# Parking the residual in four transfers and moving the first head loads, in a hybrid decoder step on Trainium2

**Profiler page.** One profiled execution on the slowest core, in us unless ns is written; L12 is line 12 of the kernel. 1 busy time (PEld: TensorE's weight loads), 2 busy tenths in 40 slices (PEclk: granted clock), 3 DMA queues, 4 the chain that ended last, 5 costly groups with the idle time before them and its releaser, 6 DMA issues.

```text
span 3258.6 us, 63715 instructions
## 1 busy us (share of the span) xinstructions
PE 3142.6 (96%) x29084; PEld 3075.6 (94%) x29084; DVE 1112.8 (34%) x1397; ACT 811.8 (25%) x1003; POOL 1249.1 (38%) x516
## 2 busy tenths in 40 slices
PE   8999999999888799999899999999999999999997
PEld 8999989999877799888799999999999999999997
DVE  6417964435865523112323212111121212111123
ACT  5432122223111323111223212222222212122221
POOL 6864433333200244222244444444444444444442
PEclk9999999999999999999999999999999999999998
DMA  7663424222200223565522222222222222222222
GB/s 270 215 185 92 104 85 131 86 93 92 99 16 3 100 91 131 175 206 193 191 91 91 91 93 96 91 91 91 92 96 92 91 91 92 95 93 91 91 92 79
DMA packets 146205, 357.60 MB, mean 110 GB/s; under 512 B 22928, under 2 KB 73360, under 8 KB 143632
## 3 DMA queue, kind: packets, MB, share of 16 engines
q1 hardware_dynamic: 111488, 317.53, 29.5%
q10 hardware_dynamic: 34448, 35.99, 3.5%
HBM read 332.34 MB, written 21.13 MB: 108 GB/s over the span
## 4 chain that ended last, share of the span: by engine, by line
PE 89%; DVE 7%; DMA 1%; issue 1%; ACT 1%; ACTq 0%; SPq 0%; DVEq 0%
PE gp L1545 80%; DVE work L340 2%; PE gp L941 1%; PE mp L941 1%; PE mp L1335 1%; PE gp L1594 1%; PE mp L1318 1%; DMA work<-in_cache_k 1%; DVE work L1172 1%; PE mp L1366 0%; PE mp L1347 0%; DVE work L1219 0%; DVE work L2017 0%; PE mp L1605 0%; DMA work<-in_cache_v 0%
## 5 line engine op out<-in xcount | busy, mean ns | idle before, releaser
L1525 POOL TENSOR_TENSOR lo<-raw,hi 128x1024 fp32r<-128x1024 f32 x512 | 1248.9, 2443 | 1967.0 <-ACT hi L1677 1946.1
L1545 PE MATMUL gp<-xh,hi 128*128 128x260 f32 x5120 | 1456.3, 284 | 13.2 <-DVE xl L1872 11.8
L1545 PE MATMUL gp<-xh,lo 128*128 128x260 f32 x5120 | 1448.1, 283 | 0.0
L1545 PE MATMUL gp<-xl,hi 128*128 128x260 f32 x5120 | 1443.6, 282 | 0.0
L1677 ACT ACTIVATE hi<-raw 128x1024 fp32r<-128x1024 f32 x516 | 545.9, 1059 | 2072.2 <-PE gp L1545 1974.5
L1545 PEld LDWEIGHTS gp<-xh,hi 128*128 128x128 f32 x5120 | 965.2, 189 | 25.4 <-issue 19.9
L1545 PEld LDWEIGHTS gp<-xl,hi 128*128 128x128 f32 x5120 | 964.3, 188 | 0.7
L1545 PEld LDWEIGHTS gp<-xh,lo 128*128 128x128 f32 x5120 | 964.4, 188 | 0.0
L1545 PE MATMUL gp<-uh,lo 128*128 128x260 f32 x2048 | 578.7, 283 | 0.0
L1545 PE MATMUL gp<-uh,hi 128*128 128x260 f32 x2048 | 578.3, 282 | 0.0
L1545 PE MATMUL gp<-ul,hi 128*128 128x260 f32 x2048 | 576.6, 282 | 0.0
(11 more groups left out here) (332 smaller groups left out, 2073.2 us busy)
## 6 DMA issues: line engine op xcount, KB each, us to landing
raw<-in_w_up SPq DMA_DIRECT2D x128, 512.0 KB, 3.2
raw<-in_w_down SPq DMA_DIRECT2D x128, 512.0 KB, 3.2
raw<-in_w_in SPq DMA_DIRECT2D x100, 512.0 KB, 3.3
raw<-in_w_k SPq DMA_DIRECT2D x32, 512.0 KB, 4.4
raw<-in_w_v SPq DMA_DIRECT2D x32, 512.0 KB, 3.8
raw<-in_w_out SPq DMA_DIRECT2D x32, 512.0 KB, 3.3
raw<-in_w_q SPq DMA_DIRECT2D x32, 512.0 KB, 5.5
work<-in_cache_k SPq DMA_DIRECT2D x32, 512.0 KB, 7.0
```

The lines of the kernel that those rows point to most:

```text
L1525: nc.gpsimd.tensor_tensor(lo[:, s, :], raw[:, s, :], hi[:, s, :].bitcast(F32), ALU.subtract).then_inc(lo_ready, 1)
L1545: last = nc.tensor.matmul(gp[:, par, h, 0:c1 - c0], w, m[:, c0:c1], start=a, stop=b)
```

**Timings so far.**

| what | value |
|---|---|
| time, median of 3 runs (lowest, highest) | 3267.49 us (3262.93, 3269.02) |
| the profiled execution: its own time, its span in the trace | 3260.78 us, 3258.6 us |
| TensorE busy, share of the span | 3142.6 us, 96% |
| share of TensorE in the chain that ended last | 89% |
| granted clock of TensorE, mean | 0.988 |
| transfer that parks X: one of 4160 KB, issue to landing | 13.5 us |
| a w_out unit of 512 KB, issue to landing, median | 3.3 us |
| a piece of cached keys of 512 KB, issue to landing, median | 7.0 us |

**Computes.**

```python
def trunk_layer(x, mk, mv, st, p, pos0):
    y, new_st = token_mixers(rmsnorm(x, p['g_mix']), st, p, pos0)   # ends with concat[...] @ w_out
    x = x + y
    x = x + cross_attention(rmsnorm(x, p['g_xa']), mk, mv, p)
    hm = rmsnorm(x, p['g_mlp'])
    x = x + jnp.square(jax.nn.relu(hm @ p['w_up'])) @ p['w_down']
    return x, new_st

def cross_attention(h, mk, mv, p):
    q = (h @ p['wq_x']).reshape(B, L, XA_HEADS, XA_HD)              # 4 heads of 512
    s = jnp.einsum('blhd,bmhd->bhlm', q, mk) * (XA_HD ** -0.5)      # 256 memory tokens
    pr = jax.nn.softmax(s, axis=-1)
    o = jnp.einsum('bhlm,bmhd->blhd', pr, mv).reshape(B, L, D_MODEL)
    return o @ p['wo_x']
```

**Change tried.** X is parked in four transfers of four tiles each, with a semaphore each, in place of one of 16 tiles. Two are issued in the output projection, ahead of its weight units 16 and 24; the third ahead of w_q unit 0 and the fourth ahead of unit 6, each behind a wait for the eviction of its last tile. The keys and values of heads 0 and 1 are loaded ahead of w_q unit 8, behind waits for the low parts of X, for the sum of squares and for the four transfers. The wait for the first spread queries (s_q), which stood in front of those loads at unit 9, now stands at unit 13, where the first pieces of the samples' cache are loaded.

```diff
+            def spill(c):
+
+                sp.wait_ge(evac, 2 * KT + IN_T + 4 * c + 6)
+                sp.dma_start(xt[:, 4 * c:4 * c + 4, :], X[:, 4 * c:4 * c + 4, :]).then_inc(S(f"x_spilled{c}"), 16)
+
...
                     for s in range(RING):
                         n = i * RING + s
+                        if name == "w_out" and n in (16, 24):
+                            spill(n // 8 - 2)
...
             for w in range(4 * KT):
+                if w == 0:
+                    spill(2)
+                if w == 6:
+                    spill(3)
                 if w == 8:
                     sp.wait_ge(S("xl"), KT + at("xl", "o"))
-                    sp.dma_start(xt, X).then_inc(S("x_spilled"), 16)
-                if w == 9:
                     sp.wait_ge(S("ss"), 3)
-                    sp.wait_ge(S("s_q"), 1)
-                    sp.wait_ge(S("x_spilled"), 16)
+                    for c in range(4):
+                        sp.wait_ge(S(f"x_spilled{c}"), 16)
                     head_load(sp, 0)
                     head_load(sp, 1)
+                if w == 13:
+                    sp.wait_ge(S("s_q"), 1)
```

**After the run.** New time over old: 0.9971, so close to no change.

| what | before | after |
|---|---|---|
| time, median (lowest to highest), 7 runs each | 3266.49 us (3260.54 to 3269.45) | 3253.97 us (3251.65 to 3256.26) |
| the profiled execution: its own time, its span | 3260.78 us, 3258.6 us | 3253.64 us, 3251.5 us |
| TensorE busy | 3142.6 us, 96% | 3143.5 us, 97% |
| granted clock of TensorE, mean | 0.988 | 0.987 |

The ratio after to before is 0.9971, 95% interval [0.9961, 0.9981]: the kernel became faster by about 9.5 us (6.2 to 12.7 us of 3266.5). The two medians of the table lie 12.5 us apart, at the upper end of that interval.

What follows compares the result with a forecast made beforehand. The prediction took TensorE to set the time, busy in nearly all of the span but standing still at head 0's attention for transfers SyncE issued late. Sum: 3267.5 - 8.8 = 3258.7 us, range 3253.5 to 3264.0.

Steps and rivals of the forecast that it cites:

- The sum: From unit 8's end to unit 9, head 0's attention: 16.66 - 7.91 = 8.75 us return, kept to the end; nothing else moves.
- The rival, cached keys that come late: Head 0's first cached keys take 12.2 us from 1325.5; 3.1 us given back, 3261.8 us; chance within 0.2%: 0.24.
- the 7 us that the forecast took: Head 0's first cached keys, issued about 1325 into an empty queue, land near 1333 at their median 7 us.
- The price of the parking transfers: Added 1 MB transfers in the output projection: about 3.4 us of queue time each, nothing on TensorE's path moves.

**Why the prediction was right, and what it left out.**

**The main cause.** The gain comes from when the transfers of attention head 0 are issued. SyncE issues all of them in program order. Before, it met the wait for the spread queries, which of these transfers only the samples' cached pieces need, ahead of the loads of the head's keys and values, and issued nothing from 1292.21 to 1324.95 us. For the first 9 us of this silence X was still being parked (issued at 1288.15 us, 13.5 us to land); the other 23 us are the queries' wait alone. TensorE ended weight unit 8 of the query projection at 1327.73 us and began unit 9 at 1344.39. Between them lie head 0's scores and the first cached keys, which take 7.91 us when their data is there. With the change the same stretch took 7.91 us, in two executions: 8.75 us back. With the head loads moved up and the queries' wait moved down to unit 13, but X parked in one transfer as before, the kernel took 3253.47 us, ratio to before 0.9969 [0.9958, 0.9981]; the change itself has 0.9971 and, run once more, 0.9965, the same within the intervals. With the parking in four transfers alone it took 3262.0 us, ratio 0.9997 [0.9987, 1.0007], and kept 16.05 us of that stretch.

**The sum.** It was forecast that all of 16.66 - 7.91 = 8.75 us would come back and nothing else would move. The two terms were read from two views, the 16.66 from the timeline and the 7.91 from the chain of waits; in one view the difference is 8.82. The stretch gave this to within 0.1 us, and from TensorE's sum of squares, just ahead of it, to the end the two profiles of the change were 9.10 and 8.40 us shorter than that of before, 8.75 in the mean. The ratio 0.9971 of the 3266.49 us before is 9.5 us, and its interval, 6.2 to 12.7 us, holds 8.8. The measured median, 3253.97 us, was 4.7 us below the forecast of 3258.7 us and near the lower end of the range of 3253.5 to 3264.0 us. Of that distance 1.0 us is the kernel before, whose median over seven runs is 3266.49 us and not the 3267.49 of three; the other 3.8 us are the medians' difference of 12.5 us against 8.75. No step of the change explains them: the code ahead of the stage alone differed by 5.1 us between two profiles of the changed kernel. That the time came out inside the range, near its end, owes something to luck; the 8.75 us of the stretch do not.

**What the 8.75 us were made of.** By TensorE's rows before: 4.59 us of waiting for the values; 8.54 - 7.07 = 1.47 us of slower scores, at a granted clock of 0.67 in the window from 1330 to 1335 us; 1.60 + 0.73 = 2.33 us of waiting for cached keys; 0.36 us in overlaps lost where the work broke off and in the pieces between. After, all four are zero. The slow scores are a cost that no list of waits shows: they follow from the standstill. Removing the wait returned them too. The forecast had this right without naming the clock, since it compared whole stretches instead of adding waits. The Trainium skill, on the page "TensorE: Matmul & The Clock Gate", section "What's actually happening", says that TensorE's clock is gated down when the engine is idle and released by activity; by that rule the loss should go with the standstill, and the trace agrees, with 0.67 before and 1.00 after in that window.

**The rival, cached keys that come late.** The strongest way to no gain was that the first cached keys would need 12.2 us from issue to landing, as before, and 3.1 us of the gain would be given back. (The 12.2 us are the second of the two pieces in the chain of waits before, 12.18 us from 1331.59; the first wait ended 11.3 us after the issue.) With the change they were issued 1.8 us ahead of the end of unit 8, where the forecast had 2.7, and needed 4.8 us, better than the 7 us that the forecast took, with nothing issued just ahead of them. The rival's mechanism is real, though: with the queries' wait moved up to unit 9, so that four weight units are issued ahead of the cached keys, these were issued 0.8 us later, took 9.1 us to land, and TensorE lost 1.84 us; before the change it was 11.7 us, behind the heads and four units. The Trainium skill, on the page "DMA: Bandwidth & Descriptors", section "Queues, rings and completion order", says that each DMA engine takes a ring's descriptors in the order in which they were put there. By that rule the keys wait for the weights, and these three landing times, 4.8, 9.1 and 11.7 us, agree. So putting the wait at unit 13 instead of 9 is the second, smaller part of the gain: 1.84 us in the one profile, and a ratio to before of 0.9978 [0.9969, 0.9987] without it.

**The price of the parking transfers.** X was parked in four transfers of 1 MB. Each was put at a quarter of the 13.5 us of the whole, 3.4 us, and it was forecast that TensorE would not notice. The three transfers that are issued among weight units took 6.1 to 6.4 us to land, the fourth 3.9 us, so this term was too low by almost half for three of the four. It made no difference: the weight unit issued right behind each of the first three landed in 4.0 to 4.2 us instead of 3.3, and TensorE was busy 20.00 of 20 us around the second and the third. In the code ScalarE takes up a unit only when TensorE is through with the one four places ahead, and from 1100 to 1290 us it stood idle for TensorE 30 times, 129.8 us in all, so the units had time to spare.

**What the prediction left out.** It took the four transfers as what lets the heads start near 1290 us. That is true (1290.32 us), but it did not ask whether 1290 was needed. Behind one parking transfer their loads start at 1304.59 us, land within 8 us each and are wanted at 1330.41 us, and the time is the same within the intervals. The larger part of the diff buys nothing measurable here.

What stays open is why the work ahead of the output projection ends at different times (its first product began at 1089.97 us before, at 1090.86 and 1085.38 us in the two profiles of the change). The 1.1 to 1.5 us that the changed kernel then lost up to the sum of squares go with the clock at the start of that projection, and a kernel without the added transfers there lost as much.

**What to carry to other kernels.**

When one engine issues all transfers in program order, look in its timeline for a silence and for the wait that ends it, and ask of each transfer behind the wait whether it needs that wait: here only the cached pieces did, and the heads, and four weight units behind them, were held for some 23 us for nothing. Price a stall by the whole stretch against a twin of it that runs undisturbed, since the slower clock behind a standstill is in no row of waits. Before splitting a transfer, compare when what waits for it lands with when it is wanted: behind the one long transfer the heads were still issued 26 us ahead of their use and took less than 8 us to land, so the split bought nothing.

**What the runs showed of the hardware that was not expected.**

A standstill of TensorE of 4.59 us, between two busy stretches, brought the granted clock of the window from 1330 to 1335 us to 0.67 and cost 1.47 us on 32 matmuls (8.54 against 7.07 us). A standstill of 3.85 us, in the kernel with the parking alone, cost 1.76 us (8.83 against 7.07). The shorter wait cost more, and windows of 1 us show why: before, the clock was already at 0.86 from 1331 to 1332 us, in the standstill, and at 0.50 when the scores began at 1332.32. In the other kernel it was still 1.00 when they began at 1331.82, and stood at 0.50 from 1333 to 1336 us, all of it while TensorE worked. Busy time times what the clock lacks to 1.00, summed over these windows, gives an estimate of 1.4 and 1.7 us. So the clock fell once in the standstill and once after the work had begun again, and in these two traces the cost goes with how much of the slow time met work. Waits of 0.7 to 1.6 us for cached keys, with busy stretches around them, left the clock at 1.00 in the windows of 5 us that hold them.
